# Index query rotations one unit later, four PSUM banks for units 4 to 7, key reciprocals behind an evacuation

## What was changed

Three schedules change; no operation is added or left out. The index queries (units 0 to 3) are rotated in the slots of units 3 to 6, three units behind instead of two, the keys (4 and 5) two units behind as before, in slots 6 and 7, so that slot 6 holds two rotations. Units 4 to 7 go to banks 6, 7, 1 and 2 instead of alternating between 6 and 7, so that units 6 to 9 wait for the evacuation of the unit four before them. The reciprocal of each key's norm is taken on VectorE two units behind the key, directly after that slot's evacuation and ahead of its weight split.

```diff
--- before.py
+++ after.py
@@ -203,7 +203,7 @@
 
 STEPS_OF_SLOT = {11 + i: [2 * i, 2 * i + 1] for i in range(4)} | {16 + 2 * i: [8 + 2 * i, 9 + 2 * i] for i in range(8)}
 TOK_SLOT, SCORE_SLOT = 10, 15
-ROT_DELAY = 2
+ROTATES_AT = {0: 3, 1: 4, 2: 5, 3: 6, 4: 6, 5: 7} | {u: u + 2 for u in range(8, 16)}
 N_ROOTS = 2
 POWER_SLOT, EXPAND_SLOT = {13: MOBA, 17: DSA}, {17: MOBA, 21: DSA}
 HALF_HD = HD // 2
@@ -420,11 +420,11 @@
 
         def z_bank(u):
 
-            return (6, 7, 1, 2)[u] if u < 4 else 6 + u % 2
+            return (6, 7, 1, 2)[u % 4] if u < 8 else 6 + u % 2
 
         def last_of_bank(u):
 
-            return u - 2 if u >= 6 else u - 4
+            return u - 2 if u >= 10 else u - 4
 
         Q_BANK = {MOBA: 5, DSA: 4}
         index_probs = lambda m: (probs, probsT)[m // 2 % 2][:, m % 2, :]
@@ -587,24 +587,23 @@
                     pool.wait_ge(qz_ready, 2 * kind + s + 1)
 
             for u in range(U_END):
-                if u - ROT_DELAY in ROTATED:
-                    i = index_among(u - ROT_DELAY, ROTATED)
-                    z = zloc[u - ROT_DELAY]
-                    normed_u = u - ROT_DELAY in NORMED
+                for r in [r for r in ROTATED if ROTATES_AT[r] == u]:
+                    i = index_among(r, ROTATED)
+                    z = zloc[r]
                     pool.wait_ge(swapped[i % 2], SWAP_INC * (i // 2 + 1))
                     nc.gpsimd.tensor_tensor(z, z, c_(C_COS, N), ALU.mult).then_inc(rot_cos, 1)
                     pool.wait_ge(rot_cos, i + 1)
                     pool.wait_ge(rot_ready, i + 1)
-                    nc.gpsimd.tensor_tensor(z, z, rot_tmp[:, i % 2, :], ALU.add).then_inc(rot_sum if normed_u else z_final, 1)
-                    if normed_u:
-                        n = index_among(u - ROT_DELAY, NORMED)
+                    nc.gpsimd.tensor_tensor(z, z, rot_tmp[:, i % 2, :], ALU.add).then_inc(rot_sum if r in NORMED else z_final, 1)
+                    if r in NORMED:
+                        n = index_among(r, NORMED)
                         pool.wait_ge(rot_sum, n + 1)
                         pool.wait_ge(zrstd_ready, n + 1)
-                        r = HD if u - ROT_DELAY == U_KAI else P
-                        nc.gpsimd.tensor_tensor(z[0:r], z[0:r], roots[0:r, n % N_ROOTS, :], ALU.mult).then_inc(z_final, 1)
-                    if u - ROT_DELAY in LAST_QUERY:
+                        h = HD if r == U_KAI else P
+                        nc.gpsimd.tensor_tensor(z[0:h], z[0:h], roots[0:h, n % N_ROOTS, :], ALU.mult).then_inc(z_final, 1)
+                    if r in LAST_QUERY:
                         pool.wait_ge(z_final, i + 1)
-                        sample_queries(LAST_QUERY[u - ROT_DELAY])
+                        sample_queries(LAST_QUERY[r])
                 if u in POWER_SLOT:
                     k = POWER_SLOT[u] - 1
                     pool.wait_ge(qms_ready, k + 1)
@@ -1129,20 +1128,18 @@
                     nc.vector.tensor_tensor(zloc[u][0:w], bank[0:w, 0:N], rstd[0:w, :], ALU.mult).then_inc(z_ready, 1)
                 else:
                     nc.vector.tensor_tensor(gates[:, u - U_GATE, :], bank[:, 0:N], rstd[:], ALU.mult).then_inc(z_ready, 1)
+                if u - 2 in NORMED:
+                    key_inverse_rms(u - 2)
                 if u:
                     split_lo(vp + u + AHEAD)
-                if u - 2 == U_KB:
-                    key_inverse_rms(U_KB)
                 for m in STEPS_OF_SLOT.get(u, []):
                     outputs_lo(m - 2)
-                if u - ROT_DELAY in ROTATED:
-                    i = index_among(u - ROT_DELAY, ROTATED)
+                for r in [r for r in ROTATED if ROTATES_AT[r] == u]:
+                    i = index_among(r, ROTATED)
                     dve.wait_ge(swapped[i % 2], SWAP_INC * (i // 2 + 1))
                     nc.vector.tensor_tensor(rot_tmp[:, i % 2, :], rot_tmp[:, i % 2, :], c_(C_SIN, N), ALU.mult).then_inc(rot_ready, 1)
                 for m in late:
                     attend_late(m)
-                if u - 1 == U_KAI:
-                    key_inverse_rms(U_KAI)
                 if u == TOK_SLOT:
                     dve.wait_ge(tok_ready, 3)
                     nc.vector.tensor_scalar(wi_p[:], tok[:, 0:2, T_WI:T_ALL], HEADS ** -0.5, HD ** -0.5,
```

## The program it belongs to

```python
def project(h, pos, w_in, q_norm_a, k_norm_a, q_norm_b, k_norm_b, gate_bias):
    qa, ka, va, qi, ki, wi, qb, kb, vb, ga, gb = split_cols(h @ w_in)
    return {
        "qa": rope(rms_norm(qa.reshape(b, t, H_A, HEAD_DIM), q_norm_a), pos),
        "ka": rope(rms_norm(ka.reshape(b, t, HKV_A, HEAD_DIM), k_norm_a), pos),
        "qi": rope(qi.reshape(b, t, H_IDX, D_IDX), pos),
        "ki": rope(ki.reshape(b, t, 1, D_IDX), pos).reshape(b, t, D_IDX),
        "kb": rope(rms_norm(kb.reshape(b, t, HKV_B, HEAD_DIM), k_norm_b), pos),
        ...
    }
```

## Baseline

| what | value |
|---|---|
| median of 3 runs | 630.87 us |
| the profiled execution | 633.81 us, span 632.2 us |
| TensorE busy | 624.7 us (99%) |
| VectorE busy | 417.3 us (66%) |
| ScalarE busy | 296.0 us (47%) |
| GpSimd busy | 135.6 us (21%) |
| a weight split on VectorE (L871), mean of 180 | 1216 ns |

### Its profile

The page is one execution under the profiler, slowest core; times in us unless marked ns, Lnnn a source line. Parts: engine busy times, 40 slices in busy tenths (PEclk is TensorE's granted clock), DMA queues, the critical chain, the costliest instruction groups (busy, mean ns, idle before and its releaser), DMA issues.

```text
span 632.2 us, 13047 instructions
## 1 busy us (share of the span) xinstructions
PE 624.7 (99%) x4798; PEld 608.8 (96%) x4798; DVE 417.3 (66%) x751; ACT 296.0 (47%) x480; POOL 135.6 (21%) x194
## 2 busy tenths in 40 slices
PE   8999999999999999999999999999999999999998
PEld 6999999999999999998889899999999999999998
DVE  5865656565555468799999839777656666574441
ACT  7554444444343345654744657554435353443330
POOL 2477775000011217553300000360000000000000
PEclk9999999999999998999999999999999999999999
DMA  8777676535554546634242315536454555556530
GB/s 326 269 241 238 207 224 211 185 128 183 182 159 153 195 134 204 195 127 135 89 134 77 124 68 170 182 118 192 141 172 161 166 166 165 159 158 200 167 108 20
DMA packets 34907, 104.80 MB, mean 166 GB/s; under 512 B 5936, under 2 KB 8624, under 8 KB 34864
## 3 DMA queue, kind: packets, MB, share of 16 engines
q1 hardware_dynamic: 30960, 98.88, 47.5%
q0 software_dynamic: 3616, 4.73, 2.6%
q10 hardware_dynamic: 288, 0.62, 0.4%
HBM read 100.23 MB, written 1.70 MB: 161 GB/s over the span
## 4 chain that ended last, share of the span: by engine, by line
PE 96%; DMA 1%; DVE 1%; SPq 1%; ACT 1%; issue 0%; ACTq 0%
PE ps L1226 30%; PE ps L1228 29%; PE ps L1227 29%; PE ps L1354 2%; PE ps L1426 1%; PE ps L1385 1%; PE ps L1460 1%; DMA raw<-in_weights 1%; SPq L497 1%; PE ps L1416 1%; PE ps L1344 1%; DMA tmp<-qi 0%; PE ps L1235 0%; PE ps L1236 0%; PE ps L1346 0%; DVE rstd L900 0%
## 5 line engine op out<-in xcount | busy, mean ns | idle before, releaser
L871 DVE TENSOR_TENSOR wlo<-raw,whi 128x1024 fp32r<-128x1024 f32 (+2 forms) x180 | 218.2, 1216 | 115.2 <-ACT whi L636 114.9
L1226 PE MATMUL ps<-nhi,whi 128*128 128x288 f32 (+1 forms) x944 | 284.1, 301 | 1.2 <-DVE nlo L895 1.2
L1227 PE MATMUL ps<-nlo,whi 128*128 128x288 f32 (+1 forms) x944 | 279.9, 297 | 0.0
L1228 PE MATMUL ps<-nhi,wlo 128*128 128x288 f32 (+1 forms) x944 | 279.0, 296 | 0.0
L636 ACT ACTIVATE whi<-raw 128x1024 fp32r<-128x1024 f32 (+2 forms) x180 | 181.0, 1029 | 123.6 <-PE ps L1228 116.3
L1226 PEld LDWEIGHTS ps<-nhi,whi 128*128 128x128 f32 (+1 forms) x944 | 177.9, 189 | 5.9 <-issue 4.8
L1228 PEld LDWEIGHTS ps<-nhi,wlo 128*128 128x128 f32 (+1 forms) x944 | 178.8, 189 | 0.0
L1227 PEld LDWEIGHTS ps<-nlo,whi 128*128 128x128 f32 (+1 forms) x944 | 178.2, 189 | 0.3
L1226 PE MATMUL ps<-hhi,whi 128*128 128x288 f32 x336 | 99.5, 296 | 0.0
L1227 PE MATMUL ps<-hlo,whi 128*128 128x288 f32 x336 | 99.1, 295 | 0.0
L1228 PE MATMUL ps<-hhi,wlo 128*128 128x288 f32 x336 | 98.8, 294 | 0.0
(11 more groups left out here) (188 smaller groups left out, 659.0 us busy)
## 6 DMA issues: line engine op xcount, KB each, us to landing
raw<-in_weights SPq DMA_DIRECT2D x164, 512.0 KB, 3.4
raw<-in_weights SPq DMA_DIRECT2D x16, 384.0 KB, 3.4
raw<-in_weights SPq DMA_DIRECT2D x4, 256.0 KB, 5.5
kt<-in_cache_kidx_a POOLq DMA_DIRECT2D x32, 32.0 KB, 2.9
kt<-in_cache_k_b POOLq DMA_DIRECT2D x16, 64.0 KB, 3.2
kt<-in_cache_k_a POOLq DMA_DIRECT2D x32, 32.0 KB, 3.2
vb_pg<-in_cache_v_b POOLq DMA_DIRECT2D x16, 64.0 KB, 3.0
cst<-in_constants SPq DMA_DIRECT2D x1, 948.0 KB, 9.4
```

What stands on the lines that cost most here:

```text
L871: nc.vector.tensor_tensor(wlo[:, v % NU, 0:nk, 0:w], raw[:, v % NR, 0:nk, 0:w], whi[:, v % NU, 0:nk, 0:w].bitcast(F32), ALU.subtract).then ...
L1226: nc.tensor.matmul(out[0:w, 0:N], h, hi, start=start and i == 0, stop=False)
L1227: nc.tensor.matmul(out[0:w, 0:N], h, lo, start=False, stop=False)
L1228: ins = nc.tensor.matmul(out[0:w, 0:N], l, hi, start=False, stop=stop and done is not False and i == len(ks) - 1)
```

## A guess before measuring

TensorE, busy 99% of the span, bounds the kernel. Of 3.8 us of losses removed, a new stop of about 2.2 us leaves some 1.6, about 1 if the clock sometimes drops: 629.9 us, range 627.6 to 631.8.

## Measured

New time over old: 1.0043, so close to no change.

The changed kernel took 635.11 us (median of 20 executions, 629.94 to 637.15) beside 631.30 us for the kernel before (20 executions, 630.49 to 633.95): a ratio of 1.0043, 95% interval 1.0028 to 1.0058. It is not the ratio of the two medians, which is 1.0060; that of the means is 1.0044. It is slower by 0.43%, and its executions are spread twice as wide. The execution that was profiled took 633.02 us, 2 us less than the median; its span is 631.4 us.

What follows compares the result with a forecast made beforehand.

Steps and rivals of the forecast that it cites:

- Both losses go: 3.8 us: TensorE after unit 5: its 2.1 us stop and the 1.7 us lost soon after to a slow clock both vanish.
- That chain keeps its pace: Half swaps through GpSimd's sums get no faster: first key's swap near 246.7, unit 8's square near 252.0, TensorE stops 2.2 us.
- The work from the swap to the square: VectorE's multiplies, evacuations, reciprocal and weight split plus ScalarE's square, from the first key's swap to unit 8's square: 5.3 us.
- If the clock drops again, next to nothing stays.: Behind the new TensorE stop: a repeated slow clock takes nearly all the remaining 1.6 us; if not always, about 1 us is left.
- The rival: Longer stop at unit 9, second key's swap late, slower split beside GpSimd, slow clock: 633.5 us; slower by over 0.5%, chance 0.07.

## Afterwards

### Why the prediction was wrong

The prediction was 629.9 us, 627.6 to 631.8, most likely within half a per cent; the measured median is 635.11 us. The stop that the change was to remove did go, and the prediction named the place where the new one would come, after unit 9 for the square of unit 8. Three terms of its sum had the wrong size: the gain (3.8 us forecast, about 2.2 in a usual execution), the new stop (2.2 us forecast, 3.5 in a long execution) and the slow clock behind it (at most 1.7 us, measured 3.3).

**The main cause.** VectorE rotates the first key in slot 6 and the second in slot 7, and each rotation waits for a half swap that crosses SBUF by DMA. So both stand ahead of the evacuation of unit 8, whose square TensorE needs after unit 9. That was so before the change too (the prediction's word that the first key's rotation "now" stands there is wrong). What is new is that TensorE, no longer stopped after unit 5, comes to that square at 249.8 us instead of 253.6, while the chain of swaps isn't faster. In an execution of 636.6 us the first key's swap came so late that VectorE stood 3.91 us before it; the square of unit 8 was ready at 253.34 us, and at 253.33 us in the trace of the kernel before. TensorE stopped 3.52 us after unit 9, and then ran 6.70 us at a granted clock of 0.51. Stop and slow clock lose 3.5 + 3.3 = 6.8 us, where a usual execution of the kernel before loses some 2.2 us at these places (below). The difference of 4.6 us is nearly all of the 4.8 us by which this execution exceeds the median of the kernel before beside it (631.80 us). Of the 20 executions of the changed kernel eleven have a mean granted clock of 0.994 or 0.995, which by estimate is a slow stretch of that length, and they are the slowest, 635.06 to 637.15 us.

Two variants show it. With the four query rotations alone put back, so that TensorE stops after unit 5 again, the kernel took 631.59 us, the time of the kernel before. With both keys' rotations one slot later, and the four banks, the moved reciprocals and the later queries kept, the swap in its trace comes just as late (247.8 us), but an evacuation, a reciprocal and a weight split run meanwhile; VectorE waits 1.04 us and TensorE doesn't stop. Its span is 628.4 us where the long execution had 635.0, and it took 629.99 us, 0.9965 of the kernel before (0.9949 to 0.9981).

**"Both losses go: 3.8 us"**, 2.1 us of stop after unit 5 and 1.7 us of slow clock behind it. The stop was read rightly, and its cause too: with the query rotations put back alone, TensorE waited there again, 1.7 us. But 3.8 us was the loss of one profiled execution of 633.81 us, 2.5 us above the median of 631.3. In 36 of 45 further executions of the kernel before, the mean granted clock was 1.0, so no slow stretch of that size followed the stop. What a usual execution had to give is about the 2.2 us (0.35% by the ratio; 1.6 us by the medians) by which the variant with both keys later is faster; the two waits in the trace with the queries put back, 1.7 us after unit 5 and 0.6 us after unit 9, come to about the same.

**"That chain keeps its pace": the swap of the first key near 246.7 us, the square of unit 8 ready near 252.0, a stop of about 2.2 us.** That the chain would not get faster was right. But one number was taken for a chain of swaps of which each waits for a sum on GpSimd, and its end varies: the first key's swap landed near 245.2 us in one execution of the changed kernel and near 247.5 us in another, the square was ready at 251.09 and 253.34 us, and the stop was 1.05 and 3.52 us. The work from the swap to the square, put at 5.3 us, took 5.9 and 5.8 us: the weight split took 1.36 us instead of 1.2, and the second multiply waited 0.54 us for its swap in the one and took 1.04 us instead of 0.4 in the other. By the clocks of the 20 executions the longer kind is the more common one.

**"If the clock drops again, next to nothing stays."** The slow clock was taken as a fixed 1.7 us. Behind the 1.05 us stop it was, with 3.40 us at 0.51. Behind the 3.52 us stop it lasted 6.70 us and lost 3.3 us, and so it did behind a stop of 3.19 us with the reciprocals undone (6.70 us at 0.50). So the slow clock alone costs more than a usual execution had to gain.

**The rival**, a longer stop at unit 9 with its slow clock, 633.5 us, was the right mechanism with too small a size. It blamed the second key's swap. Moving that rotation alone left 4 of 10 executions at 633 to 635 us; it took both keys. (Its chance of 0.07 was for slower by over 0.5%; the measured ratio of 1.0043 stays just within that bound, and the 0.76 given to "within 0.5%" is met by luck, since a gain was forecast.)

**What stays open.** With the four banks undone alone the kernel took 632.59 us (ratio 1.0013, 1.0000 to 1.0027), which is less than the changed kernel and was not expected. None of its ten executions has a mean granted clock below 0.997, so the long slow stretch is what it is spared; why is not shown. So the four banks seem to have a share in the loss, but only together with the later queries: with the queries put back and the four banks kept, nothing was lost. With the reciprocals undone alone it took 632.60 us (0.9991 to 1.0038), too wide to say whether they have a share. And why the first key's swap took 3.8 us to land in some executions and 5 us in others is not known.

### What to carry to other kernels

On an engine that takes its work in order, a step that waits for a transfer belongs behind the work that is ready without it: the same late swap cost a stop of 3.5 us of TensorE with an evacuation, a reciprocal and a weight split behind it, and none with these ahead. When a stop is removed upstream, look for the places that had used it as slack, here a square that had been ready 0.26 us before TensorE came: unless what feeds them gets faster, the stop only moves there. And before a loss is read off one profiled execution, set that execution's own time beside the median.

### What the runs showed of the hardware

- The clock after short stops isn't settled by their length. It fell to half (1.2 of 2.4 GHz) for 3.4 us behind stops of 1.05, 1.92 and 2.05 us, and stayed at full behind one of 1.65 us. Behind stops of 3.19 and 3.52 us it was at half from the first matmuls on, for 6.70 us.
- GpSimd's sum of two 128 x 288 float32 tiles took 0.80 us alone (at 244.41 us of the long execution, VectorE idle) and 1.68 us beside a weight split of VectorE that reads two tiles and had begun 0.36 us earlier. Where the sum began first, by 0.05 us (at 234.11 us of the same execution), it took 0.81 us and the split 1.83 us instead of 1.2: in these rows the later of the two pays. The Trainium skill ("GPSIMD Engine Reference", section "Key points") says that GpSimd shares its SBUF interfaces with VectorE, with contention where VectorE's instruction has two SBUF inputs; the trace agrees, with 0.88 us for one collision. Here it lies in the chain that releases the next swap.
- The swap of one tile, four copies of 36 KB, landed 3.8 us after its first issue in one execution and 5.0 us in another of the same kernel.
